# Windowed attention with v as the loaded operand and early division, and a reordered key normalisation, in a hybrid attention/RWKV-7/MoE layer

### What does this kernel compute?

```python
D_MODEL = 1024; SEQ = 512; ATT_HEADS = 8; ATT_KV_HEADS = 2; HEAD_DIM = 64; WINDOW = 128; BLOCK = 128

def windowed_attention(q, k, v, sink):          # q (B,S,512), k and v (B,S,128)
    qb = q.astype(F32).reshape(B, nb, BLOCK, ATT_KV_HEADS, ATT_GROUP, HEAD_DIM) * (HEAD_DIM ** -0.5)
    kb, vb = kv_blocks(k), kv_blocks(v)         # the block before, the own one, the one after
    s = jnp.einsum('bnqhgd,bnshd->bnhgqs', qb, kb)
    ...
    m = jnp.maximum(jnp.max(logits, axis=-1, keepdims=True), sk)
    p = jnp.exp(logits - m)
    p = p / (jnp.sum(p, axis=-1, keepdims=True) + jnp.exp(sk - m))
    o = jnp.einsum('bnhgqs,bnshd->bnqhgd', p, vb)
    return o.reshape(B, S, ATT_Q)

def centred_shift(p, mu):
    ...
    return p + mu[0] * (prev - p) + mu[1] * (nxt - p)

def rwkv7_bidir(feat, mu, ...):
    f = centred_shift(feat.astype(F32), mu.astype(F32))
    r, k, v, wd, ad, gd = jnp.split(f, RWKV_OFFSETS, axis=-1)
    ...
    kk = (k * k_k.astype(F32)).reshape(B, T, H, N)
    kk = kk / jnp.maximum(jnp.sqrt(jnp.sum(kk * kk, axis=-1, keepdims=True)), 1e-12)
    # the scan takes decay, kd, v, -kk, kk * a and r, for both directions
```

### What does the change do?

The attention's second product now loads v (128 keys x 64 channels) and streams the transposed probabilities (128 queries), two heads into the two halves of one PSUM bank, so that the result comes out with channels on partitions and needs no transposes. The division by the sum is done by VectorE on the probabilities, two heads at a time, ahead of their transposes; the copies of the transposed probabilities go from VectorE to ScalarE, with four buffers where there were two. In the preparation of the scan the copies into `Pc` go from VectorE to ScalarE, the key normalisation comes first, the product of `A_` and `LC` is cut into its two directions, and four of the late shifts are placed between the pieces.

```diff
--- before.py
+++ after.py
@@ -148,9 +148,8 @@
         v_nat = at(176, 8 * KB)
 
 
-        p_all, pT = at(48, HEADS * 3 * P), [at(60, 3 * P), at(61.5, 3 * P)]
+        p_all, pT = at(48, HEADS * 3 * P), [at(60, 3 * P), at(61.5, 3 * P), at(174, 3 * P), scan_keep[:, 0:3 * P]]
         gate_stage = [at(168 + 2 * n, T) for n in range(3)]
-        o_nat = at(174, T)
 
 
         A_low = [at(104, 8 * KB), at(144, 8 * KB)]
@@ -708,14 +707,6 @@
 
             pe.wait_ge(sem("att_copy"), 6)
             pe.wait_ge(sem("A_made"), 8)
-            def heads_turned(q):
-                pe.wait_ge(sem("o_ready"), q + 1)
-                if q:
-                    pe.wait_ge(sem("attT_ready"), q)
-                for m in range(4):
-                    ins = nc.tensor.transpose(bank(7)[:, m * P:(m + 1) * P], o_nat[:, m * P:(m + 1) * P], ident)
-                ins.then_inc(sem("attT_mm"), 1)
-
             for q in range(TT):
                 lo, hi = max(q - 1, 0), min(q + 2, TT)
                 g0 = 8 + 24 * q
@@ -728,14 +719,12 @@
                         mm(bank(h)[:, 0:(hi - lo) * P], by(q_scaled, QB)[head(h), j, q * P:(q + 1) * P],
                            k_att[head(h), lo * P:hi * P], start=True, stop=True).then_inc(sem("scores_mm"), 1)
                     gate_products(g0 + 2 * j, g0 + 2 * j + 2)
-                    if q and j == 1:
-                        heads_turned(q - 1)
                 gate_products(g0 + 8, g0 + 8 + ahead)
                 g0 += 8 + ahead
 
                 def transpose_probs(h):
                     n = q * HEADS + h
-                    pe.wait_ge(sem("probs_ready"), n + 1)
+                    pe.wait_ge(sem("probs_scaled"), n + 1)
                     if n >= 2:
                         pe.wait_ge(sem("pT_ready"), n - 1)
                     for j in range(hi - lo):
@@ -743,24 +732,27 @@
                                                   p_all.rearrange("p (h t) -> p h t", h=HEADS)[:, h, j * P:(j + 1) * P], ident)
                     ins.then_inc(sem("pT_mm"), 1)
 
-                transpose_probs(0)
-                for h in range(HEADS):
-                    n = q * HEADS + h
-                    if h < HEADS - 1:
-                        transpose_probs(h + 1)
-                    more = 2 if h < doubled else 1
+                if q > 1:
+                    pe.wait_ge(sem("attT_ready"), q - 1)
+                for h in range(2):
+                    transpose_probs(h)
+                for k in range(HEADS // 2):
+                    more = (3 if k < doubled else 2)
                     gate_products(g0, g0 + more)
                     g0 += more
-                    if h == 0 and q:
-                        pe.wait_ge(sem("o_ready"), q)
-                    pe.wait_ge(sem("pT_ready"), n + 1)
+                    if k < HEADS // 2 - 1:
+                        for h in range(2 * k + 2, 2 * k + 4):
+                            transpose_probs(h)
+                    n = q * HEADS + 2 * k
+                    pe.wait_ge(sem("pT_ready"), n + 2)
                     for j in range(hi - lo):
-                        ins = mm(bank(6)[:, h * HD:(h + 1) * HD], pT[n % 2][:, j * P:(j + 1) * P],
-                                 by(v_nat_att, TT)[:, lo + j, (h // 4) * HD:(h // 4 + 1) * HD],
-                                 start=(j == 0), stop=(j == hi - lo - 1))
-                    ins.then_inc(sem("pv_mm"), 1)
+                        for h in range(2):
+                            ins = mm(bank(6 + q % 2)[head(h), k * P:(k + 1) * P],
+                                     by(v_nat_att, TT)[:, lo + j, (k // 2) * HD:(k // 2 + 1) * HD],
+                                     pT[(n + h) % 4][:, j * P:(j + 1) * P], start=(j == 0), stop=(j == hi - lo - 1))
+                            if j == hi - lo - 1:
+                                ins.then_inc(sem("pv_mm"), 1)
             gate_products(100, 104)
-            heads_turned(TT - 1)
 
 
             Tv = Tt.rearrange("p (d x t) -> p d x t", d=DIRS, x=32)
@@ -1331,6 +1323,13 @@
             fn(LC, LC, ACT.Exp, scale=-1.0).then_inc(sem("exps_done"), 1)
             for n in range(3, 6):
                 att_out(n)
+            pcv = Pc.rearrange("p (s d m) -> p d m s", s=STEPS, d=DIRS)
+            e5 = E_.rearrange("p (d m s t) -> p d m s t", d=DIRS, m=PAIRS, s=STEPS)
+            fn(pcv[:, 0], e5[:, 0, :, :, CHUNK - 1], ACT.Copy)
+            for st in range(STEPS):
+                ins = fn(pcv[:, 1, :, st], e5[:, 1, :, STEPS - 1 - st, 0], ACT.Copy)
+                if st == STEPS - 1:
+                    ins.then_inc(sem("Pc_ready"), 1)
             act.wait_ge(sem("v_T"), 1)
             fn(v_nat_att, bank(4), ACT.Copy).then_inc(sem("v_nat_out"), 1)
             for i, n in enumerate((1, 2, 3, 0)):
@@ -1354,15 +1353,29 @@
                 act.wait_ge(sem("att_max"), q + 1)
 
                 fn(ast[:, 3, :], ast[:, 2, :], ACT.Exp).then_inc(sem("sink_exp"), 1)
-                for h in range(HEADS):
+                def prob_exp(h):
                     fn(pv[:, h, 0:nk * P], pv[:, h, 0:nk * P], ACT.Exp, bias=ast[:, 1, h:h + 1],
                        accum_out=ast[:, 4, h:h + 1]).then_inc(sem("probs_ready"), 1)
-                    if h == 2 and q < 3:
-                        gate_out(3 * q + 2)
+
+                def pT_copy(h):
+                    n = q * HEADS + h
+                    act.wait_ge(sem("pT_mm"), n + 1)
+                    if n >= 4:
+                        act.wait_ge(sem("pv_mm"), n - 3)
+                    fn(pT[n % 4][:, 0:nk * P], bank(4 + n % 2)[:, 0:nk * P], ACT.Copy).then_inc(sem("pT_ready"), 1)
+
+                for h in range(4):
+                    prob_exp(h)
+                if q < 3:
+                    gate_out(3 * q + 2)
+                for h in range(HEADS):
+                    if h < 4:
+                        prob_exp(h + 4)
+                    pT_copy(h)
                 for idx in ((3,), (6,), (9,), (11, 12))[q]:
                     gate_out(idx)
-                act.wait_ge(sem("attT_mm"), q + 1)
-                fn(by(attT, 4)[:, :, q * P:(q + 1) * P], by(bank(7), 4), ACT.Copy) \
+                act.wait_ge(sem("pv_mm"), HEADS * (q + 1))
+                fn(by(attT, 4)[:, :, q * P:(q + 1) * P], by(bank(6 + q % 2), 4), ACT.Copy) \
                     .then_inc(sem("attT_ready"), 1)
 
 
@@ -1635,29 +1648,23 @@
                     v.reciprocal(kk_row, kk_row).then_inc(sem("kk_inv"), 1)
             dve.sem_inc(sem("kd_made"), 1)
 
-            dve.wait_ge(sem("exps_done"), 1)
-            pcv = Pc.rearrange("p (s d m) -> p d m s", s=STEPS, d=DIRS)
-            e5 = E_.rearrange("p (d m s t) -> p d m s t", d=DIRS, m=PAIRS, s=STEPS)
-            s(v.tensor_copy(pcv[:, 0], e5[:, 0, :, :, CHUNK - 1]))
-            for st in range(STEPS):
-                s(v.tensor_copy(pcv[:, 1, :, st], e5[:, 1, :, STEPS - 1 - st, 0]))
-            dve.sem_inc(sem("Pc_ready"), 1)
-            dve.wait_ge(sem("exps_done"), 3)
-            s(v.tensor_tensor(A_, A_, LC, ALU.mult))
             for m in range(PAIRS):
                 dve.wait_ge(sem("kk_spread"), m + 1)
                 v.tensor_tensor(by(KKt, 4)[:, m, :], by(KKt, 4)[:, m, :], bank(4 + m), ALU.mult) \
                     .then_inc(sem("kk_normed"), 1)
+            dve.wait_ge(sem("exps_done"), 3)
             dve.wait_ge(sem("kk_normed"), 4)
+            shifted_next = EARLY
             for d in range(DIRS):
                 h = slice(d * 2048, (d + 1) * 2048)
+                s(v.tensor_tensor(A_[:, h], A_[:, h], LC[:, h], ALU.mult))
                 s(v.tensor_tensor(A_[:, h], A_[:, h], KKt, ALU.mult))
-            dve.wait_ge(sem("exps_done"), 2)
-            for d in range(DIRS):
-                h = slice(d * 2048, (d + 1) * 2048)
+                shift(shifted_next)
                 s(v.scalar_tensor_tensor(LW[:, h], LW[:, h], -1.0, KKt, ALU.mult, ALU.mult))
+                shift(shifted_next + 1)
+                shifted_next += 2
             dve.sem_inc(sem("beta_ready"), 1)
-            for n in range(EARLY, FB):
+            for n in range(shifted_next, FB):
                 shift(n)
 
 
@@ -1716,24 +1723,17 @@
                 s(v.tensor_tensor(ast[:, 0, :], ast[:, 0, :], sinks, ALU.max))
                 s(v.tensor_tensor(ast[:, 2, :], sinks, ast[:, 0, :], ALU.subtract))
                 v.tensor_scalar(ast[:, 1, :], ast[:, 0, :], -1.0, None, ALU.mult).then_inc(sem("att_max"), 1)
-                for h in range(HEADS):
-                    n = q * HEADS + h
-                    dve.wait_ge(sem("pT_mm"), n + 1)
-                    if n >= 2:
-                        dve.wait_ge(sem("pv_mm"), n - 1)
-                    v.tensor_copy(pT[n % 2][:, 0:w], bank(4 + n % 2)[:, 0:w]).then_inc(sem("pT_ready"), 1)
+                for h in range(0, HEADS, 2):
+                    dve.wait_ge(sem("sink_exp"), q + 1)
+                    dve.wait_ge(sem("probs_ready"), q * HEADS + h + 2)
```

(18 more changed lines are left out.)

### Where does the old version spend its time?

One profiled execution on the slowest core, in us unless ns is written; L12 is line 12 of the kernel. 1 busy time (PEld: TensorE's weight loads), 2 busy tenths in 40 slices (PEclk: granted clock), 3 DMA queues, 4 the chain that ended last, 5 costly groups with the idle time before them and its releaser, 6 DMA issues.

```text
span 1559.5 us, 21760 instructions
## 1 busy us (share of the span) xinstructions
PE 1399.8 (90%) x9331; PEld 670.4 (43%) x9331; DVE 465.1 (30%) x801; ACT 206.0 (13%) x403; POOL 39.0 (3%) x45
## 2 busy tenths in 40 slices
PE   5999899999798995999889889889889889889888
PEld 2444445555676644453243343343343343343232
DVE  3799745851235425101201100201200201200102
ACT  2034002211331111110010010010010010010002
POOL 2003030000000000000000000000000000000000
PEclk9999999999899996999999999999999999999999
DMA  9952142262303456799999999999999999999996
GB/s 349 394 171 85 55 109 81 82 171 60 138 4 133 155 216 276 299 428 428 428 429 428 427 430 428 428 429 429 429 427 429 429 429 427 428 429 429 427 425 256
DMA packets 91556, 485.54 MB, mean 311 GB/s; under 512 B 36107, under 2 KB 53597, under 8 KB 62437
## 3 DMA queue, kind: packets, MB, share of 16 engines
q1 hardware_dynamic: 91437, 484.59, 76.4%
q10 hardware_dynamic: 56, 0.01, 0.0%
HBM read 470.93 MB, written 10.50 MB: 309 GB/s over the span
## 4 chain that ended last, share of the span: by engine, by line
PE 57%; DMA 29%; DVE 9%; issue 2%; ACT 1%; SPq 1%; DVEq 0%; PEldq 0%; ACTq 0%
PE psum L1158 14%; DMA arena<-in_exp_w_up_dram 14%; DMA arena<-in_exp_w_gate_dram 13%; PE psum L1173 9%; PE psum L673 6%; PE psum L1139 4%; PE psum L1071 4%; PE psum L585 3%; DMA arena<-in_ada_w_dram 3%; PE psum L994 2%; PE psum L1262 1%; DVE arena L1553 1%; PE psum L758 1%; PE psum L1193 1%; PE psum L804 1%
## 5 line engine op out<-in xcount | busy, mean ns | idle before, releaser
L1158 PE MATMUL psum<-arena 128*64 128x512 f32 x2048 | 471.1, 617 | 82.7 <-DMA arena<-in_exp_w_up_dram 62.3
L1158 PEld LDWEIGHTS psum<-arena 128*64 128x64 f32 x2048 | 164.8, 142 | 382.1 <-issue 381.8
L1173 PE MATMUL psum<-arena 128*64 128x512 f32 x960 | 209.2, 593 | 7.9 <-issue 6.1
L585 PE MATMUL psum<-arena 128*128 128x512 f32 x336 | 147.7, 600 | 8.9 <-DVE arena L1589 7.5
L1173 PEld LDWEIGHTS psum<-arena 128*64 128x64 f32 x960 | 80.7, 137 | 130.7 <-issue 130.5
L673 PE MATMUL psum<-arena 128*128 128x512 f32 x256 | 123.9, 606 | 0.0
L585 PEld LDWEIGHTS psum<-arena 128*128 128x128 f32 x336 | 63.9, 192 | 90.6 <-issue 87.9
L1969 DVE TENSOR_TENSOR arena<-arena,psum 128x512 f32<-128x512 f32 x32 | 19.8, 682 | 266.9 <-PE psum L1158 266.9
L1983 DVE TENSOR_TENSOR arena<-psum,arena 128x1024 f32<-128x1024 f32 x7 | 8.6, 1225 | 252.9 <-PE psum L1173 252.9
L1961 DVE TENSOR_TENSOR arena<-arena,psum 128x512 f32<-128x512 f32 x32 | 19.8, 682 | 167.6 <-ACT arena L1490 167.6
L1481 ACT ACTIVATE arena<-psum,arena 128x128 f32<-128x128 f32 x64 | 24.3, 457 | 325.5 <-PE psum L1139 325.5
(11 more groups left out here) (281 smaller groups left out, 1128.0 us busy)
## 6 DMA issues: line engine op xcount, KB each, us to landing
arena<-in_exp_w_gate_dram SPq DMA_DIRECT2D x64, 2048.0 KB, 25.0
arena<-in_exp_w_up_dram SPq DMA_DIRECT2D x64, 2048.0 KB, 26.8
arena<-in_exp_w_down_dram SPq DMA_DIRECT2D x60, 2048.0 KB, 26.9
arena<-in_ada_w_dram SPq DMA_DIRECT2D x24, 1024.0 KB, 9.5
arena<-in_w_in_dram SPq DMA_DIRECT2D x16, 1024.0 KB, 5.7
arena<-in_exp_w_down_dram SPq DMA_DIRECT2D x8, 1024.0 KB, 27.0
arena<-in_x_dram SPq DMA_DIRECT2D x2, 2048.0 KB, 8.3
gate_pre<-arena SPq DMA_DIRECT2D x16, 256.0 KB, 6.0
```

The costliest lines, as they stand in the source:

```text
L585: ins = mm(bank(b % 4), by(w_ring[g % 2], KC)[:, k, j * P:(j + 1) * P], by(hT, KC)[:, k, :], start=(k == 0), stop=(k == KC - 1))
L1158: ins = mm(bank(4 * kind + n)[e * 64:(e + 1) * 64, :], by(xeT, KC)[:, k, e * 64:(e + 1) * 64], by(ring[(j + e) % RING], 2)[:, r, n * 512:( ...
L1173: ins = mm(bank(4 + n)[e * 64:(e + 1) * 64, :], by(hidT, FBLK)[:, 4 * kk + b, e * 64:(e + 1) * 64], by(ring[(j + e) % RING], 4)[:, b, n * ...
```

### What were the times without the change?

| | |
|---|---|
| median of 3 runs | 1563.49 us (1562.85 to 1565.43) |
| profiled execution, its time and its span | 1561.25 us, 1559.5 us |
| busy shares of the span | PE 90%, VectorE (DVE) 30%, ScalarE (ACT) 13%, GpSimd (POOL) 3% |
| stretch 155 to 180 us, of 25.00 us | PE busy 17.46, DVE busy 24.10, ACT busy 0.00, granted TensorE clock 0.87 |
| stretch 288 to 322 us (attention, q = 2), of 34.00 us | PE busy 33.79, DVE busy 27.44, ACT busy 7.88, clock 1.00 |
| four transposes of the result (L716) | 0.60 us |
| one 128x512 product with the full array, full clock (L585) | 27.73 us for 64 |
| 2048 of 128x512 on half the array's columns, in the experts (L1158) | 471.1 us busy |

### Did it help?

The edit hardly moved the run time (-0.22%).

The changed kernel takes 1559.54 us (median of 11 runs, 1556.97 to 1561.04) against 1563.0 us (11 runs, 1560.23 to 1565.43): a ratio of 0.9978, 95% interval 0.997 to 0.9987. It is 3.5 us faster. The forecast was 10 us, 1553.5.

A forecast was written before the change was run, and what follows sets the result against it. Two stretches were taken to set the end: TensorE's wait for VectorE's late shift (6.5 us gain) and the attention, bound by TensorE's own queue (net 3.5 us). Together 10 us: 1553.5 us, between 1547.5 and 1559.5.

The forecast's parts named there:

- the attention 3.5 us shorter: Attention: less TensorE work minus waiting for the division ahead of the transposes would net 3.5 us.
- The long wait of TensorE for the late shifts: Projection stretch: shifts placed between the pieces would end TensorE's 7.5 us wait for VectorE, worth about 6.5 of 9.3 us.
- some 3 us had been left for it: Projection stretch: the turning of v needs the fourth late shift, so some 3 us of TensorE waiting would stay there.
- GpSimd would hold up VectorE's first products in part: Preparation of the scan: VectorE's new first products would be partly held up by GpSimd; no separate size given.
- Eight microseconds less work for TensorE in the attention: Attention: some 6 us less over 32 heads in the product with v, 2 us more for transposes that go.
- 6 us for the product with v: Attention: about 0.78 us a head would become an estimated 0.7 us a pair, some 6 us less over 32 heads.
- the product bound by the loads of the probabilities: Attention before the change: the product with v, about 0.78 us a head over three key blocks, is bound by these loads.
- The four sets of transposes that go: Attention: four sets of transposes are no longer needed, worth 2 us.
- The division ahead of the transposes: Attention: sum, reciprocal and scaling delay the first transposes, near 2 us in tiles 1 and 2, less in the last, 4.5 us in all.
- the strongest way to a slower kernel: Attention: VectorE's small operations between inverse steps cost 1 us on each of 16 pairs, giving 1567 us; slower had chance 0.06.

### Why was the prediction wrong: the projection stretch gained nearly as forecast, the attention lost instead of gaining?

**The main cause.** The change made the kernel 3.5 us faster (ratio 0.9978, 0.997 to 0.9987), where 10 us were forecast. Its whole gain comes from the preparation of the scan (the reordered key normalisation and the copies into `Pc` on ScalarE): with that part alone the kernel took 1556.92 us, 6.0 us less than before. The kernel with the new attention alone took 1563.93 us, no gain at all (ratio 1.0004, 0.9994 to 1.0013), and in the trace the attention lasts 132.68 us against 130.81. The change takes 3.8 us of work from TensorE there, and 1.9 us of standing still that the kernel had before (1.6 of it one wait, which the forecast had left out), and makes TensorE stand still for 7.5 us. Half of these 7.5 us had not been foreseen: 3.7 us of waits for copies that had moved to ScalarE. The forecast had the attention 3.5 us shorter and it became 1.9 us longer: 4.2 us too much was expected of TensorE's work, 3.7 us of waits had no term, and against these stand 0.7 us by which the division cost less and the 1.9 us of before.

**The long wait of TensorE for the late shifts, by which VectorE frees its banks, would end, worth 6.5 us: right in mechanism, near in size.** TensorE's wait of 7.5 us ahead of sixteen instructions of the projection went, and one of 2.6 us came in ahead of the turning of v (128 small products with an identity matrix), where some 3 us had been left for it. The projection stretch, from the broadcast of the key norms to the last three projection blocks, shortened by 5.3 us in the changed kernel. It could have been 7.1: with the key normalisation alone the wait was 2.36 us, the granted clock stayed at 1.00 and the 128 small matrix instructions behind it took 3.95 us, while in the whole change the mean clock over them was 0.69 and they took 5.50. The forecast had no term for this slower clock. No run separates the move of the copies from the new order and from the shifts placed between the pieces.

**GpSimd would hold up VectorE's first products in part: right, and it explains the wait that was left.** VectorE gave up 14.8 us of copies, but its first two products now lie beside GpSimd's and take 10.3 us more than they take alone. The product of `A_` and `KKt` over 128x2048 took 10.80 us beside GpSimd's long product and 2.29 us alone. With GpSimd's product put behind VectorE's, and nothing else changed, it took 2.29 us at once, TensorE did not wait, and the kernel took 1554.19 us, 0.9947 of the time before where the whole change took 0.9978. The Trainium skill says the same of this pair, in "SBUF — State Buffer", section "Who interferes with whom": a VectorE instruction with two inputs in SBUF contends with a GpSimd instruction that reads SBUF, and the one that issued later stands still. The trace agrees in both directions: VectorE's 128x2048 product takes 4.08 us behind GpSimd's first one, GpSimd's 128x4096 product takes 10.76 us behind VectorE's where it takes 8.85 us alone, and then VectorE's takes 10.80.

**Eight microseconds less work for TensorE in the attention: the term was mis-sized, and measured 3.8.** Its larger part, 6 us for the product with v, set the 0.78 us that a group of six instructions shows for one head against an estimated 0.7 us for two heads. The sum is wrong in itself: these figures give 0.86 us a pair of heads, 6.9 us for the eight pairs over three key blocks alone, and more with the eight pairs over two. The reading behind it is wrong too, as the records of TensorE overlap: such a group starts at 314.28 and ends at 315.06, and the next transposes start at 314.89, after 0.61 us. What counts is the distance between repetitions. In the kernel before, two heads with their four gate instructions lie 3.61 us apart, start to start:

```profile
312.47 0.78 PE L758 MATMUL psum<-arena 128*128 128x64 f32 x6
...
316.08 0.78 PE L758 MATMUL psum<-arena 128*128 128x64 f32 x6
```

and in the kernel after 3.38 us, from one pair of transposes to the next:

```profile
313.56 0.82 PE L731 MATMUL psum<-ident,arena 128*128 128x128 f32 x6
...
316.94 0.82 PE L731 MATMUL psum<-ident,arena 128*128 128x128 f32 x6
```

That is 0.23 us a pair over three key blocks, 1.9 us for eight such pairs; over two key blocks the distance was 2.95 us before and 2.94 after. The products with v themselves went from two times 0.61 us to 0.81 us a pair, from their start to that of the next group, and the transposes and gate products beside them took some 0.2 us more. The forecast had also called the product bound by the loads of the probabilities; no run shows that. The four sets of transposes that go are worth about 0.44 us each, 1.8 us in all, near the 2 us forecast. With the waits of the next two paragraphs gone as well, TensorE's work was 4.7 us less than before the change. The Trainium skill says in "Perfetto Trace Analysis", section "Tensor Engine Instruction (MATMUL, LD_WEIGHTS)", that TensorE's end times in a profile are estimates and do not observe the drain of the array. The overlap of 0.17 us seen here fits that.

**The division ahead of the transposes would cost 4.5 us: right, 3.8 us.** Sum, reciprocal and scaling stand between the exponentials and a tile's first transposes, and the gate products in front of them had been just enough to cover the exponentials. With these steps left out the waits fell to 0.2 us and the attention took 129.47 us, 3.2 us less than in the whole change.

**What the sum lacked: the copies moved to an engine whose queue was waiting for TensorE.** The prediction gave no price to the move of the copies of the transposed probabilities from VectorE to ScalarE. ScalarE works through its instructions in the program's order, and between its fourth and its fifth exponential stood the eviction of a gate block (its copy out of PSUM), which TensorE completes only after the first transposes: in the third tile ScalarE stood still for 2.42 us there, and copied at 308.04 what TensorE had transposed soon after 305.0. Before the change such an eviction stood behind the third exponential and delayed exponentials that nobody needed yet, as TensorE waited 0.2 us for exponentials in the whole attention; now the copies queued up behind it, the two PSUM banks of the transposes stayed full, and TensorE waited 3.7 us in six places of three tiles. With that eviction moved behind the copies, and nothing else changed, these waits were gone, the attention took 128.36 us, 4.3 us less, and the kernel 1553.23 us, 0.9948 of the time before. This step had no term in the forecast. With the eviction moved and the division left out in one kernel the attention took 124.58 us: both losses are real and add up.

**As the strongest way to a slower kernel the prediction named VectorE's small operations, which would cost 1 us on each of 16 pairs of heads: this did not come; the unforeseen waits were for ScalarE.** With the eviction moved, TensorE's waits are 4.0 us, and 3.8 of them lie at the starts of tiles, where the division had its own term; 0.2 us are left for all the other pairs. (The price did not add up either: 16 us on the forecast of 1553.5 give 1569.5, not the 1567 named.)

**What stays open.** The start of the key norms' broadcast on TensorE moves between 140.4 and 145.1 us over the kernels' profiles, and what follows the attention between 1201.7 and 1206.1 us, without any edit there; medians therefore differ from the sums of the stretches by up to 2 us, and a difference of that size outside the two stretches is not explained here.

### What carries over to other kernels?

When an operation is moved to an idle engine, look at what stands ahead of it in that engine's queue and whom that waits for: ScalarE's busy time rose from 206.0 to 218.1 us here and had room to spare, but one eviction ahead of the copies in each of three tiles cost 4.3 us together. Read the price of a TensorE group from the distance between repetitions, not from the length of its records. Where VectorE has products with both inputs in SBUF on its way to something that TensorE waits for, let GpSimd's long products run at another time: one more wait in GpSimd's program shortened the projection stretch by 4.2 us here.

### What was not expected of the hardware?

A pause of 2.63 us cost the clock here, and only after the pause had ended. In the whole change TensorE stood still for 2.63 us ahead of the turning of v. The granted clock was 1.00 until the pause ended, 0.83 over the first 1.04 us of work behind it, and 0.50 (1.2 GHz) from 181 to 184 us; the 128 instructions took 5.50 us. They took 5.50 us as well in the three other kernels with a pause of 2.47 to 2.63 us. With the key normalisation alone the pause was 2.36 us, the clock stayed at 1.00 and the instructions took 3.95 us, 1.55 us less. As only one profile has the shorter pause, whether its length or something else kept the clock is not shown.

VectorE and GpSimd hold each other up in turns. A 128x2048 product of VectorE lasted 10.80 us and ended 2.14 us after GpSimd's 128x4096 product, about its time alone; that product of GpSimd had itself lasted 10.76 us, as it had begun beside VectorE's product before.
